# Dense products of a streaming encoder on weighted, not yet normalised x, with 1/rms of each token applied where the PSUM banks are emptied

## The chip, the cores and the metric

The program runs on one core of one Trainium2 chip, in one launch. The metric is the device time of an execution in microseconds (us). The kernel before takes 1638.14 us (median of three runs, 1638.13 to 1638.17). The core has a matrix engine (TensorE, PE in the rows), a vector engine (VectorE, DVE), a scalar engine (ScalarE, ACT), a general one (GpSimd, POOL) and a queue that issues DMAs (SyncE, SP). Each engine works through its own instructions in order, and semaphores hold them together.

## The reference

One layer is computed for two streams: 256 frames of a new prompt and 32 frames of a running one, 288 tokens in all, of 2048 channels. Everything starts from one combined projection of the normalised input:

```python
h = rmsnorm(x, norm1_g[l])           # x * rsqrt(mean(x*x) + eps) * g, per token
proj = h @ w_in[l]                   # 2048 x 14336
q, k, v, xb, yg, ga, gb = jnp.split(proj, splits, axis=-1)
o_a = sb_attention(q, k_all, v_all, q_offset)       # stick-breaking attention, 16 heads
xc, conv_new = causal_conv(xb, conv_prev[l], conv_w[l], conv_b[l])
h_seq, h_last = rg_lru(xc, h_prev[l], lru_wa[l], lru_ba[l], lru_wx[l], lru_bx[l], lru_lambda[l])
o_b = jax.nn.gelu(yg) * h_seq
mixed = jax.nn.sigmoid(ga) * (o_a @ w_pa[l]) + jax.nn.sigmoid(gb) * (o_b @ w_pb[l])
x = x + mixed @ w_o[l]
x = x + hmoe(rmsnorm(x, norm2_g[l]), ...)           # 4 groups of 4 experts, top 2 in the top group
```

`rg_lru` is a gated linear recurrence over the tokens of a channel: two gates from 128 x 128 block products of the convolved xc, then a scan. All values are float32, and K, V, the last three conv rows and the last recurrence state are returned too.

## The kernel before, in words

**Products.** Activations lie channel-major: a tile is 128 channels x 288 tokens. A dense weight comes as tiles of 128 output columns x 2048 inputs (1 MB), one `ring` buffer of four each, loaded by SP. Float32 products are made of three passes in a rounded float32: ACT copies a half tile to `wH` (the rounded upper part, `split`, L767 to L774), DVE subtracts it from the tile and gets `wL` (L1659 to L1665), and PE adds `wH` x `hH`, `wH` x `hL` and `wL` x `hH` for each of 16 input blocks (`tile_product`, L1206 to L1226): 48 matmuls a tile, into bank `acc[0]` or `acc[1]` in turn. The call `ahead` does both splits for the tile two places further on; there are four half buffers of `wH` and of `wL`, so a half is split when PE has done with the same half two tiles earlier.

**The start.** SP loads x token-major in four DMAs, half of the first weight tile, nine small DMAs of parameters, and the rest. ACT squares x and takes the root of the mean, DVE divides (`norm`, L1671 to L1683), PE turns the normalised x and the parameters into channels (L1187 to L1204), and ACT and DVE write `hH` and `hL` from the banks, with the gain of the norm applied there. PE runs matmuls of ones meanwhile.

**Stage 1, the recurrence (tiles 0 to 31).** For each of 16 blocks n of 128 channels there are two tiles, xb(n) and y(n). PE: xb(n), the two gate products of block n-1 (`gate_products`), y(n). ACT (`lru`, L818 to L841): split of xb(n+1), copy of xb(n) out of the bank to `xpad`, gate values `rg`, `ig`, `th`, `sq` of n-1, split of y(n+1), the rounding `oH` of the result of n-1, and the gelu of y(n), which frees bank `acc[1]`. POOL: the convolution of block n from `xpad` to `xc` (L687 to L704), 8 operations. DVE (`lru`, L1713 to L1730): a few columns, `wL` of xb(n+1), copies of the last conv rows (`states`), `recurrence(n-1)` (L1732 to L1758, from `t1` to `ob`), `wL` of y(n+1), `oL` of n-1 (`lower`). The first two blocks are written out ahead of the loop (`peeled`).

**Stage 2 to 4.** `gated`: 16 pairs of a gate tile and a w_pb tile; ACT takes the sigmoid of the gate tile straight from its bank (`gate_out`), DVE multiplies the other bank by it (`gate_add`). Then PE turns `states` to rows (L1270), ACT copies them and issues four DMAs. Attention: q, k and v tiles of 16 heads; ACT empties each bank (`take`, L910 to L918), and the three steps of the head before stand between the tiles. Then 16 gated pairs with w_pa and 16 tiles of w_o.

**The experts.** x comes again channel-major (`x_again`), is added to the last product, turned to tokens, routed, and 16 experts are streamed (192 MB).

The order of the work is written out by hand on every engine; there is no planner.

Of the kernel before, what the change touches and what calls it, by code (L numbers as in the profile page):

```python
# [22 lines left out]
P = 128  # L23
D = 2048
# [32 lines left out]
FIRST_LEAD = 3  # L57
# [66 lines left out]
C_N2, NP2 = 80, 96  # L124
FAR = 4096.0
NCONST, NCONST2 = 24, 13
NPARAM = 10
# [34 lines left out]
def build(nc, x_prompt, x_sample, x_channels, cache_kT, cache_v, state_conv, state_lru, norm1_g, w_in, conv_w,  # L162
          conv_b, lru_wa, lru_ba, lru_wx, lru_bx, lru_lambda, w_pa, w_pb, w_o, norm2_g,
          router_group_w, router_group_b, router_sub_w, router_sub_b, expert_w_up, expert_w_down,
          final_norm_g, y_prompt, y_sample, keysT, prompt_v, prompt_conv, prompt_lru,
          sample_v, sample_conv, sample_lru):
# [22 lines left out]
    eps_t = sb("eps_t", [TB, 1])  # L189
    warm = sb("warm", [TB, 4])  # L190
    prm = sb("prm", [P, P])
    prm2 = sb("prm2", [P, NP2])
    gup = sb("gup", [P, KT])
# [6 lines left out]
    br = sb("br", [TB, 20])  # L200
# [52 lines left out]
    prow = sb("prow", [P, P])  # L253
    prow2 = sb("prow2", [NP2, P])
# [6 lines left out]
    statesT = sb("statesT", [P, P])  # L261
# [5 lines left out]
    x0 = sb("x0", [TB, FT, D])  # L267
    xn0 = sb("xn0", [TB, FT, D])
# [91 lines left out]
    xT_v = x_channels.rearrange("f m p t -> p f m t")  # L360
    xp = x_prompt[0, 0:2 * TB, :].rearrange("(f p) d -> p f d", p=TB)
    xp_tail = x_prompt[0, 2 * TB:TP, :]
# [4 lines left out]
    wa_v = lru_wa[0].rearrange("n c d -> c n d")  # L367
    wx_v = lru_wx[0].rearrange("n c d -> c n d")
# [14 lines left out]
    def chan(a):  # L383

        return a.rearrange("r (n p) -> (r n) p", p=P)

    with ExitStack() as ctx:
# [11 lines left out]
        x_in = [sem(f"x_in{f}") for f in range(FT)]  # L399
# [9 lines left out]
        par_ps, par_ready, negh_ready = sem("par_ps"), sem("par_ready"), sem("negh_ready")  # L409
        ssq_ready, rms_ready, xn_ready = sem("ssq_ready"), sem("rms_ready"), sem("xn_ready")  # L410
        h_ps, hH_ready, h_ready = sem("h_ps"), sem("hH_ready"), sem("h_ready")
# [3 lines left out]
        x_again = sem("x_again")  # L415
# [7 lines left out]
        states_ps, states_ready = sem("states_ps"), sem("states_ready")  # L423
# [48 lines left out]

        block = ctx.enter_context(nc.Block())
# [3 lines left out]
        def _(sp):  # L477
# [695 lines left out]
        def _(pe):  # L1173
# [29 lines left out]
            for k in range(FIRST_LEAD):  # L1203
                first_turn(k)  # L1204
# [996 lines left out]
```

## Time and profile before

| | us |
|---|---|
| median of 3 runs | 1638.14 |
| the profiled execution | 1639.32 |
| its span, first to last instruction | 1637.5 |
| PE busy | 1580.5 |
| DVE busy | 707.6 |
| ACT busy | 627.8 |
| POOL busy | 141.3 |

The profiled execution spends 1.8 us outside its span. The table of busy time is an average over stages that have different limits; what a stage waits for is read from that stage. The times of the stages, read from the rows of single instructions: the first dense product starts at 19.8 us, stage 1 lasts to about 252, the gated tiles to 457, attention to about 827, the second gated pairs and w_o follow, and the stream of expert weights fills the rest.

### The profile page before, as it was taken

To read this page: it belongs to the slowest core of one execution; us is meant where nothing else is said; L and a number is where in the kernel's file an instruction comes from. 1 tells how busy PE (TensorE), PEld (TensorE's weight loads), DVE (VectorE), ACT (ScalarE), POOL (GpSimd) and SP (SyncE) were. 2 spreads that over 40 slices of the span, in tenths; PEclk is the share of its full clock that TensorE was granted. 3 is DMA by queue.
4 is the path that set the end of the run, shared out by engine and by line. 5 is a ranking of instruction groups with operands and counts; after the bars stand their busy time and mean duration, and the time that the engine had idled before them with its cause. 6 is when DMAs were issued, how large, how long until landed. Compare 5 with 4: busy or idle time off the path is not lost.

```text
span 1637.5 us, 27781 instructions
## 1 busy us (share of the span) xinstructions
PE 1580.5 (97%) x10825; PEld 1277.9 (78%) x10825; DVE 707.6 (43%) x1120; ACT 627.8 (38%) x1062; POOL 141.3 (9%) x193
## 2 busy tenths in 40 slices
PE   7999999999999999999999999999999999899896
PEld 7999999999999999999999999999533333333221
DVE  5888897434444544444444444654311110210111
ACT  6666666333344444444443333543211211301212
POOL 2544451000000000000000000000000000000000
PEclk9999999999999999999999999999999999999999
DMA  7344344443554455445444447685899999999995
GB/s 221 136 161 155 151 160 176 183 155 154 186 205 154 150 190 189 156 150 183 109 196 156 178 179 212 255 308 201 346 396 416 421 421 421 421 420 422 420 421 238
DMA packets 95545, 400.04 MB, mean 244 GB/s; under 512 B 26368, under 2 KB 45680, under 8 KB 50384
## 3 DMA queue, kind: packets, MB, share of 16 engines
q1 hardware_dynamic: 85312, 385.41, 62.1%
q0 software_dynamic: 2544, 8.85, 1.4%
q10 hardware_dynamic: 7616, 4.79, 0.9%
q8 instruction: 48, 0.79, 0.2%
q14 instruction: 25, 0.20, 0.0%
HBM read 389.51 MB, written 13.43 MB: 246 GB/s over the span
## 4 chain that ended last, share of the span: by engine, by line
PE 78%; DMA 10%; ACT 4%; issue 3%; DVE 3%; POOL 1%; SPq 0%; ACTq 0%; DVEq 0%; POOLq 0%
PE bank L1222 16%; PE bank L1224 16%; PE bank L1223 16%; PE bank L1435 14%; DMA raw<-in_expert_w_up 5%; DMA raw<-in_expert_w_down 4%; PE bank L1461 2%; PE bank L1397 2%; PE bank L1395 2%; PE bank L1396 2%; ACT wH L773 1%; PE bank L1326 1%; PE bank L1486 1%; ACT L839 1%; PE bank L1502 1%
## 5 line engine op out<-in xcount | busy, mean ns | idle before, releaser
L1222 PE MATMUL bank<-hH,wH 128*128 128x288 f32 x1792 | 538.4, 300 | 5.8 <-ACTq L841 2.6
L1224 PE MATMUL bank<-hH,wL 128*128 128x288 f32 x1792 | 531.3, 296 | 0.0
L1664 DVE TENSOR_TENSOR wL<-ring,wH 128x1024 fp32r<-128x1024 f32 x320 | 388.1, 1230 | 330.8 <-ACT wH L773 322.9
L1223 PE MATMUL bank<-hL,wH 128*128 128x288 f32 x1792 | 523.4, 292 | 0.0
L773 ACT ACTIVATE wH<-ring 128x1024 fp32r<-128x1024 f32 x319 | 334.5, 1057 | 478.1 <-PE bank L1224 436.1
L1222 PEld LDWEIGHTS bank<-hH,wH 128*128 128x128 f32 x1792 | 337.3, 188 | 12.4 <-issue 6.5
L1223 PEld LDWEIGHTS bank<-hL,wH 128*128 128x128 f32 x1792 | 341.7, 191 | 0.5 <-issue 0.2
L1224 PEld LDWEIGHTS bank<-hH,wL 128*128 128x128 f32 x1792 | 336.4, 188 | 0.0
L1435 PE MATMUL bank<-raw,hgs 128*64 128x512 f32 x1024 | 244.8, 602 | 20.6 <-DMA raw<-in_expert_w_up 14.8
L1435 PEld LDWEIGHTS bank<-raw,hgs 128*64 128x64 f32 x1024 | 65.4, 136 | 158.0 <-issue 103.1
L1222 PE MATMUL bank<-oH,wH 128*128 128x288 f32 x512 | 151.8, 296 | 0.4 <-DVE oL L1763 0.4
L1224 PE MATMUL bank<-oH,wL 128*128 128x288 f32 x512 | 151.8, 297 | 0.0
L1223 PE MATMUL bank<-oL,wH 128*128 128x288 f32 x512 | 149.3, 292 | 0.0
L1435 PE MATMUL bank<-raw,actT 128*64 128x512 f32 x512 | 124.1, 600 | 7.0 <-DMA raw<-in_expert_w_down 6.6
L2036 DVE SCALAR_TENSOR_TENSOR silu<-bank,es,silu 64x512 f32<-64x512 f32 x16 | 12.1, 756 | 205.0 <-ACT silu L1065 200.8
L1223 PEld LDWEIGHTS bank<-oL,wH 128*128 128x128 f32 x512 | 97.6, 191 | 0.0
L1222 PEld LDWEIGHTS bank<-oH,wH 128*128 128x128 f32 x512 | 96.2, 188 | 1.0 <-DVE oL L1763 0.7
L1224 PEld LDWEIGHTS bank<-oH,wL 128*128 128x128 f32 x512 | 95.9, 187 | 0.0
L1435 PEld LDWEIGHTS bank<-raw,actT 128*64 128x64 f32 x512 | 33.4, 136 | 78.2 <-issue 60.8
L1065 ACT ACTIVATE silu<-bank,es 64x512 f32<-64x512 f32 x16 | 10.9, 681 | 185.3 <-PE bank L1435 185.2
L1397 PE MATMUL bank<-hH,wL 128*128 128x288 f32 x256 | 75.8, 296 | 0.0
L1395 PE MATMUL bank<-hH,wH 128*128 128x288 f32 x256 | 75.7, 296 | 0.0
(312 smaller groups left out, 1457.0 us busy)
## 6 DMA issues: line engine op xcount, KB each, us to landing
raw<-in_expert_w_up SPq DMA_DIRECT2D x128, 1024.0 KB, 26.7
ring<-in_w_in SPq DMA_DIRECT2D x111, 1024.0 KB, 5.2
raw<-in_expert_w_down SPq DMA_DIRECT2D x64, 1024.0 KB, 27.0
ring<-in_w_pb SPq DMA_DIRECT2D x16, 1024.0 KB, 6.8
ring<-in_w_pa SPq DMA_DIRECT2D x16, 1024.0 KB, 6.9
ring<-in_w_o SPq DMA_DIRECT2D x16, 1024.0 KB, 5.2
kcT<-in_cache_k SPq DMA_DIRECT2D x16, 256.0 KB, 2.7
cV<-in_cache_v SPq DMA_DIRECT2D x16, 256.0 KB, 3.0
```

Source lines behind the costliest of these rows:

```text
L773: a.activation(wH[2 * (slot % 2) + half][:, :, :], ring[slot][:, 8 * half:8 * half + 8, :], ACT.Copy).then_inc(hi_ready, 1)
L839: a.activation(gy[:, :], acc[1][:, 0:T], ACT.Gelu_apprx_tanh).then_inc(gy_ready, 1)
L1222: pe.matmul(dst, hi, rH[:, k, :], start=(k == 0), stop=False)
L1223: pe.matmul(dst, hi, rL[:, k, :], start=False, stop=False)
L1224: ins = pe.matmul(dst, lo, rH[:, k, :], start=False, stop=(k == KT - 1))
L1326: pe.matmul(ov[:, TP:T], cV[:, b, kb, :], pS[:, kb * TS:(kb + 1) * TS], start=(kb == 0), stop=False, skip_group_check=True)
L1395: pe.matmul(dst, hi, hH[:, k, :], start=(k == 0), stop=False, skip_group_check=True)
L1396: pe.matmul(dst, hi, hL[:, k, :], start=False, stop=False, skip_group_check=True)
L1397: ins = pe.matmul(dst, lo, hH[:, k, :], start=False, stop=(k == KT - 1), skip_group_check=True)
L1435: ins = pe.matmul(dst[c * ES:(c + 1) * ES, :], w, raw[slot][:, 1024 * half + 512 * c:1024 * half + 512 * (c + 1)], start=first, stop=last)
L1461: return pe.matmul(dst.rearrange("p (e s) -> p e s", e=count), xs[0:CAP, c:c + 2 * P - 1:2], R[:, first:first + count, 0, :].bitcast(F32), ...
L1664: v.tensor_tensor(lo[:, :, :], ring[slot][:, 8 * half:8 * half + 8, :], hi[:, :, :].bitcast(F32), ALU.subtract).then_inc(lo_ready, 1)
```

## The change

x is loaded channel-major alone, in four quarters of four channel blocks. As a quarter lands, ACT and DVE write `hH` and `hL` of x times the gain of the norm, without 1/rms; no transposes stand ahead of the first product. The sum of squares of a token is made beside this: POOL squares two quarters, ACT the two others, POOL adds them up, and PE sums over the channels with a matrix of ones (`sum_squares`), placed in the third tile, xb(1). ACT takes the root, DVE the reciprocal `rb`, which holds 1/rms of each token in every partition. Each bank of a dense product is multiplied by `rb` when it is emptied: xb on POOL, after ACT's copy (`xpad` times `rbp`); y, q, k, v and the gates on DVE, where ACT emptied them before. The first four tiles go to four banks of their own (0, 1, 6, 7), as `rb` is not there yet. All parameters come packed in one DMA on ACT's queue, the gate weights of a block in one, the router weights in one; the states go out as they lie, in one DMA, without the turn.

```diff
+            x_quarter(0)
+            sp.dma_start(tile_of(0)[:, 0:D // 2], w_in_v[:, COL["xb"], 0:D // 2]).then_inc(half_in, 16)
+            x_quarter(1)
+            x_quarter(2)
+            sp.dma_start(tile_of(0)[:, D // 2:], w_in_v[:, COL["xb"], D // 2:]).then_inc(ring_in[0], 16)
+            x_quarter(3)
...
+            own = Steps(pool, sumsq_s)
+            for q in range(2):
+                pool.wait_ge(x_in[q], 16)
+                own.step(pool.tensor_tensor(sqx[:, q, :], x0[:, q, :], x0[:, q, :], ALU.mult))
+            own.settle()
+            own.link(pool.tensor_tensor(sqx[:, 0, :], sqx[:, 0, :], sqx[:, 1, :], ALU.add))
+            for q in range(2, QUARTERS):
+                pool.wait_ge(square_ready, q - 1)
+                own.link(pool.tensor_tensor(sqx[:, 0, :], sqx[:, 0, :], sqx[:, q, :], ALU.add))
+            own.step(pool.tensor_tensor(sqx[:, 0, 0:2 * T], sqx[:, 0, 0:2 * T], sqx[:, 0, 2 * T:4 * T], ALU.add))
...
+            pool.wait_ge(rb_ready, 1)
+            pool.tensor_copy(rbp[:, HIST:HIST + TP], rb[:, 0:TP]).then_inc(rb_ready, 1)
...
+                    st.link(pool.tensor_tensor(xpad[:, :], xpad[:, :], rbp[:, :], ALU.mult))
...
+            def upper_x(q):
+
+                for k in range(QK * q, QK * (q + 1)):
+                    a.activation(hH[:, k, :], x_tile(k), ACT.Copy, scale=gain_col(k)).then_inc(hH_ready, 1)
...
+            ahead(T_LRU, 4, 0, 0)
+            a.wait_ge(sumsq_ps, 1)
+            a.activation(root[:, :], tr[0][:, 0:T], ACT.Sqrt, bias=eps_p[:, :], scale=1.0 / D)\
+             .then_inc(rms_ready, 1)
...
-                    a.wait_ge(half_done, 2 * (tile + 2))
-                    a.activation(gy[:, :], acc[1][:, 0:T], ACT.Gelu_apprx_tanh).then_inc(gy_ready, 1)
-                    a.wait_ge(gy_ready, n + 1)
-                    a.sem_inc(acc_used[1], 1)
+                    a.wait_ge(yraw_ready, n + 1)
+                    a.activation(gy[:, :], gy[:, :], ACT.Gelu_apprx_tanh).then_inc(gy_ready, 1)
...
-                a.wait_ge(half_done, 2 * (base + 2 * m + 1))
+                a.wait_ge(graw_ready, m + m0 + 1)
                 need(a, mix_ready, m + m0)
-                a.activation(sg[:, :], acc[0][:, 0:T], ACT.Sigmoid).then_inc(sg_ready, 1)
...
+                a.activation(sg[:, :], graw[:, :], ACT.Sigmoid).then_inc(sg_ready, 1)
...
-            a.wait_ge(states_ps, 1)
-            a.activation(statesT[:, :], tr[0][:, 0:P], ACT.Copy).then_inc(states_ready, 1)
...
+            a.dma_start(last_states, states[:, :]).then_inc(st_out, 16)
...
+            ahead(T_LRU, 4, 0, 0)
+            v.wait_ge(rms_ready, 1)
+            v.reciprocal(rb[:, :], root[:, :]).then_inc(rb_ready, 1)
...
-                    v.wait_ge(xb_ready, 2 * n + 2)
+                    v.wait_ge(conv_s, CONV_STEPS * n + 1)
                     v.tensor_copy(states3[:, 0:3, ds(n, 1)], xpad[:, TP:TP + HIST]).then_inc(tails_ready, 1)
...
                     if prev:
                         lower(n - 1)
+                    v.wait_ge(half_done, 2 * (T_LRU + 2 * n + 2))
+                    v.tensor_tensor(gy[:, :], lru_banks[2 * b + 1 if first else 1][:, 0:T], rb[:, :], ALU.mult)\
+                     .then_inc(yraw_ready, 1)
+                    v.wait_ge(yraw_ready, n + 1)
+                    v.sem_inc(acc_used[1], 1)
...
+            def gate_raw(base, m, m0):
+
+                v.wait_ge(half_done, 2 * (base + 2 * m + 1))
+                need(v, sg_ready, m + m0)
+                v.tensor_tensor(graw[:, :], acc[0][:, 0:T], rb[:, :], ALU.mult).then_inc(graw_ready, 1)
+                v.wait_ge(graw_ready, m + m0 + 1)
+                v.sem_inc(acc_used[0], 1)
...
             recurrence(KT - 1, 1)
+            gate_raw(T_PB, 0, 0)
             lower(KT - 1)
...
                         ahead(T_ATT, 12, i, 3 * j + c)
+                        v.wait_ge(half_done, 2 * (T_ATT + 3 * head + c + 1))
...
+                        v.tensor_tensor(dst[:, j % 2, :], acc[(3 * j + c) % 2][:, 0:T], rb[:, :], ALU.mult)\
+                         .then_inc(qkv_ready, 1)
```

Two places of stage 1 show how the order changes. The first is DVE's turn of one block in the loop; numbers behind `wL` are buffers, and the rows of the recurrence between `t` and `ob` are left out. Before:

```order
L1718 COPY cw<-prm 128x5
...
L1664 TENSOR_TENSOR wL_115<-ring_109,wH_111 128x1024 [waits hi_ready]
...
L1723 REGISTER_ALU [waits xb_ready]
L1723 COPY states<-xpad 128x3
...
L1738 TENSOR_SCALAR t_82<-th 128x291 [waits xc_ready,th_ready]
...
L1755 TENSOR_TENSOR ob<-gy,hs 128x256 [waits gy_ready]
...
L1664 TENSOR_TENSOR wL_117<-ring_110,wH_113 128x1024 [waits hi_ready]
...
L1763 TENSOR_TENSOR oL<-ob,oH 128x288
```

The same turn of DVE in the changed kernel, to the first row of the next block:

```order
L1698 COPY cw<-prm_all 128x5
...
L1648 TENSOR_TENSOR wL_112<-ring_106,wH_108 128x1024 [waits hi_ready]
...
L1704 REGISTER_ALU [waits conv_s]
L1704 COPY states<-xpad 128x3
...
L1726 TENSOR_SCALAR t_79<-th 128x291 [waits xc_ready,th_ready]
...
L1743 TENSOR_TENSOR ob<-gy,hs 128x256 [waits gy_ready]
...
L1648 TENSOR_TENSOR wL_114<-ring_107,wH_110 128x1024 [waits hi_ready]
...
L1751 TENSOR_TENSOR oL<-ob,oH 128x288
...
L1715 TENSOR_TENSOR gy<-bank,rb 128x288 [waits half_done]
...
L1698 ISA [waits yraw_ready,xc_ready]
```

The emptying of y stands at the end of DVE's turn, behind the recurrence, both `wL` halves and `oL`, and the `states` copies wait for POOL's multiplication (`conv_s`) where they waited for ACT's copy.

The second place is ACT at the end of the same turn, from `oH` to the first split of the next block. Before:

```order
L859 ACTIVATE oH<-ob 128x288
...
L839 ACT_TABLE_LOAD
L839 ACTIVATE gy<-bank 128x288 [waits half_done]
...
L773 ISA [waits gy_ready]
...
L773 ACTIVATE wH_111<-ring_107 128x1024 [waits half_done]
```

And in the changed kernel:

```order
L871 ACTIVATE oH<-ob 128x288
...
L853 ACT_TABLE_LOAD
L853 ACTIVATE gy<-gy 128x288 [waits yraw_ready]
...
L787 ACTIVATE wH_108<-ring_104 128x1024 [waits half_done]
```

The gelu reads what DVE wrote, and the split of the next xb tile stands behind it.

## Rows read from the trace of the kernel before

**Rows 1.** The page: busy time by engine; the chain that ended last, by engine.

```profile
PE 1580.5 (97%) x10825; PEld 1277.9 (78%) x10825; DVE 707.6 (43%) x1120; ACT 627.8 (38%) x1062; POOL 141.3 (9%) x193
...
PE 78%; DMA 10%; ACT 4%; issue 3%; DVE 3%; POOL 1%; SPq 0%; ACTq 0%; DVEq 0%; POOLq 0%
```

**Rows 2.** Busy time by stretch: from:to, length, busy by engine, PE clock, DMA.

```profile
60.00:116.00 56.00, 56.00 (x412) 55.10 (x411) 48.57 (x84) 37.49 (x55) 27.78 (x32) 1.00 0.44 159
116.00:252.00 136.00, 133.42 (x960) 128.28 (x959) 121.28 (x209) 94.36 (x138) 67.09 (x77) 1.00 0.43 162
```

**Rows 3.** Timeline of ACT, one block of stage 1: start, length, [idle before <-releaser].

```profile
171.73 0.45 ACT L859 ACTIVATE oH<-ob 128x288 f32 x1 [3.55 <-DVEq L1757]
172.19 1.28 ACT L839 ACT_TABLE_LOAD   x1
173.49 0.41 ACT L839 ACTIVATE gy<-bank 128x288 f32<-128x288 f32 x1
174.42 2.01 ACT L773 ACTIVATE wH<-ring 128x1024 fp32r<-128x1024 f32 x2 [0.52 <-ACT gy L839]
...
178.03 0.63 ACT L851 ACTIVATE th<-rg,negh 128x291 f32<-128x291 f32 x1
```

**Rows 4.** Timeline of DVE in the same block.

```profile
171.79 2.36 DVE L1664 TENSOR_TENSOR wL<-ring,wH 128x1024 fp32r<-128x1024 f32 x2 [0.24 <-DVE ob L1756]
174.07 0.45 DVE L1763 TENSOR_TENSOR oL<-ob,oH 128x288 f32 x1
...
175.51 2.36 DVE L1664 TENSOR_TENSOR wL<-ring,wH 128x1024 fp32r<-128x1024 f32 x2 [0.84 <-ACT wH L773]
...
178.70 0.62 DVE L1738 TENSOR_SCALAR t<-th 128x291 f32<-128x291 f32 x1 [0.20 <-ACT th L851]
...
185.84 0.19 DVE L1756 TENSOR_TENSOR ob<-gy,hs 128x32 f32<-128x32 f32 x1
```

**Rows 5.** Timeline of POOL in the same block.

```profile
176.94 1.46 POOL L697 TENSOR_TENSOR xc<-xpad,cw 128x291 f32<-128x291 f32 x1 [6.87 <-ACT xpad L827]
178.48 0.67 POOL L698 TENSOR_TENSOR ct<-xpad,cw 128x291 f32<-128x291 f32 x1
```

**Rows 6.** Timeline of PE: first matmul of y(2), of y(15), of tile 34.

```profile
62.63 0.51 PE L1222 MATMUL bank<-hH,wH 128*128 128x288 f32 x1
...
245.29 0.39 PE L1222 MATMUL bank<-hH,wH 128*128 128x288 f32 x1 [0.54 <-ACTq L841]
...
266.34 0.40 PE L1222 MATMUL bank<-hH,wH 128*128 128x288 f32 x1 [0.44 <-ACTq L870]
```

**Rows 7.** Timeline of DVE, last recurrence (POOL idle) and first gated bank.

```profile
261.85 0.31 DVE L1738 TENSOR_SCALAR t<-th 128x291 f32<-128x291 f32 x1 [0.22 <-ACT th L851]
262.19 1.98 DVE L1739 RECIPROCAL rc<-t 128x291 f32<-128x291 f32 x1
...
267.18 0.18 DVE L1756 TENSOR_TENSOR ob<-gy,hs 128x32 f32<-128x32 f32 x1
...
279.75 0.46 DVE L1783 TENSOR_TENSOR mixed<-bank,sg 128x288 f32<-128x288 f32 x1 [4.03 <-PE bank L1224]
```

**Rows 8.** Timeline of the start, all engines, to the first gate product.

```profile
6.77 1.91 ACT L782 ACTIVATE xn<-x 96x2048 f32<-96x2048 f32 x1 [3.64 <-DMA x<-in_x_prompt]
...
18.62 1.67 ACT L811 ACTIVATE hH<-bank,prm 128x288 fp32r<-128x288 f32 x4 [0.35 <-PE bank L1193]
...
36.57 2.83 DVE L1664 TENSOR_TENSOR wL<-ring,wH 128x1024 fp32r<-128x1024 f32 x2
...
46.50 0.98 PE L1243 MATMUL bank<-xc,gate_w 128*128 128x291 f32 x2 [1.81 <-POOL xc L703]
```

**Rows 9.** Timelines of PE and DVE: first q tile; last head's weights and transposes.

```profile
458.73 0.40 PE L1222 MATMUL bank<-hH,wH 128*128 128x288 f32 x1 [1.20 <-ACT statesT L903]
...
839.34 0.38 DVE L1845 SCALAR_TENSOR_TENSOR wS<-sgS,restS,rS 128x160 f32<-128x160 f32 x1
...
839.52 0.59 PE L1311 MATMUL bank<-ident,wP 128*128 128x128 f32 x3
```

More of the change, by code:

```diff
@@ L56 @@
 PU, PD = KT // 2, FM
-FIRST_LEAD = 3
 EARLY, EARLY_FROM = 8, 6
@@ L260, in build @@
     states = sb("states", [P, P])
-    statesT = sb("statesT", [P, P])
+    graw = sb("graw", [P, T])
     sg = sb("sg", [P, T])
@@ L397, in build @@
         dnb, upb, work = bank[4:6], bank[6], bank[7]
-        x_in = [sem(f"x_in{f}") for f in range(FT)]
+        x_in = [sem(f"x_in{q}") for q in range(QUARTERS)]
+        half_in = sem("half_in")
         par_in, gain_in = sem("par_in"), sem("gain_in")
@@ L586, in _ @@
                     sp.wait_ge(mixsplit_ready, 4)
-                    sp.wait_ge(x_again, 48)
+                    for f in range(FT):
+                        sp.wait_ge(x_in[f], 32)
                 if 0 <= n < EARLY:
@@ L804, in _ @@
-            own.settle()
-            a.wait_ge(par_ready, 1)
-            for k in range(KT):
-                if k == 5:
-                    a.wait_ge(ring_in[0], 16)
-                    split(0, 0, 1, (1,))
-                a.wait_ge(h_ps, k + 1)
-                a.activation(hH[:, k, :], bank[4 + k % 4][:, 0:T], ACT.Copy,
-                             scale=prm[:, C_N1 + k:C_N1 + k + 1]).then_inc(hH_ready, 1)
+            for q in (1, 2):
+                a.wait_ge(x_in[q], 16)
+                upper_x(q)
@@ L813, in _ @@
+            a.wait_ge(ring_in[0], 16)
+            split(0, 0, 1, (1,))
+            a.wait_ge(x_in[3], 16)
+            upper_x(3)
             split(1, 1, 1)
+            for q in range(2, QUARTERS):
+                a.activation(sqx[:, q, :], x0[:, q, :], ACT.Square).then_inc(square_ready, 1)
             own.link(a.activation(lz[:, 0, :], prm2[:, C_LAM:C_LAM + KT], ACT.Abs))
             a.activation(lz[:, 1, :], lz[:, 0, :], ACT.Exp, scale=-1.0).then_inc(par_ready, 1)
+            ahead(T_LRU, 4, 0, 0)
@@ L821, in lru @@
                     tile = T_LRU + 2 * n
-                    ahead(T_LRU, 4, i, 2 * b)
+                    first = isinstance(n, int)
+                    src = lru_banks[2 * b if first else 0]
+                    if not (first and n == 0):
+                        ahead(T_LRU, 4, i, 2 * b)
                     a.wait_ge(half_done, 2 * (tile + 1))
@@ L901, in _ @@
             gates(T_PB, 0, 0)
[L902 to L918 removed]
+            a.wait_ge(ob_ready, KT)
+            a.dma_start(last_states, states[:, :]).then_inc(st_out, 16)
             def store_keys(b, head):
@@ L1226, in tile_product, with sum_squares @@
                         ins.then_inc(half_done, 1)
+            def sum_squares():
+                pe.wait_ge(sumsq_s, SUMSQ_STEPS)
+                for c in range(2):
+                    ins = pe.matmul(tr[0][:, 0:T], ones32[:, :], sqx[:, 0, c * T:(c + 1) * T],
+                                    start=(c == 0), stop=(c == 1))
+                ins.then_inc(sumsq_ps, 1)
             def lru(i):
@@ L1902, in _ @@
                 if m == 0:
-                    v.wait_ge(x_again, 48)
+                    for f in range(FT):
+                        v.wait_ge(x_in[f], 32)
                 v.wait_ge(half_done, 2 * (T_WO + m + 1))
```

323 lines of the change are left out of this document (147 added, 176 removed).

## The prediction

> **What bounds the kernel now.** I read the page first, then the windows by stage, then the timelines of ACT, DVE, POOL and PE in stage 1, last the stretches where the change takes something away. The page says PE: 97% busy, 78% of the chain that ended last [rows 1]. That is an average. From 60 to 116 us PE has no idle time at all; from 116 to 252 us it is busy 133.4 of 136 us while DVE is busy 121.3 [rows 2], 89% of the stretch, and the PE rows wait on ACT's release of the y bank [rows 6]. So stage 1 is bound by PE only at first and then by a ring through DVE and ACT. The ring can be read in one block: `ob` of the block before ends 0.24 us ahead of 171.79, at 171.55 [rows 4]; ACT rounds it (171.73), loads the gelu table, runs the gelu at 173.49, then splits the next xb tile from 174.42 [rows 3]; DVE's `wL` follows at 175.51; ACT's `th` ends at 178.66 and DVE starts the recurrence at 178.70, which ends at 186.03 [rows 3, 4]. That turn takes 14.48 us, and the mean over the 13 blocks from y(2) at 62.63 to y(15) at 245.29 is 14.05 [rows 6]. PE has slack of about half a microsecond in such a turn, so whatever lengthens the ring lengthens the kernel, block by block. The later stages are PE's or the expert stream's, and shift as a whole.
>
> **Stage 1, the ring.** The change moves the emptying of y from ACT, where it stood straight behind `oH`, to the end of DVE's turn, and puts the gelu, and with it ACT's split of the next xb tile, behind that. I call E(n) the end of DVE's multiplication for y(n) and follow the turn to E(n+1):
> - E to the gelu, 0.08, and its 0.41; then the gap to the split, 0.52 in the row shown with a wait that goes away [rows 3], taken at 0.3: `wH` starts at 0.8.
> - `wL` starts 1.09 behind `wH` (174.42 to 175.51) and two halves take 2.36 [rows 3, 4]: they end at 4.25.
> - From there to `t` it was 0.83 (177.87 to 178.70, with the `states` copies between) [rows 4]: 5.1. The copies now wait for POOL's new multiplication. POOL began 2.52 behind `wH` [rows 3, 5], so at 3.3; an operation of this width takes 0.67 free and 1.46 beside `wL` [rows 5], so it ends at 4.0 to 4.8, and `t` comes at 5.1 to 5.6. I take 5.3.
> - The recurrence, `t` to the end of `ob`: 7.33 beside the convolution [rows 4], 5.5 with POOL idle (261.85 to 267.36) [rows 7]. POOL's work starts about as early before `t` as now and is one operation longer, so I take 7.0, near the first.
> - `ob` to the end of `oL`: 2.97 (171.55 to 174.52) [rows 4]. The multiplication from the bank: 0.46 as the gated bank took [rows 7], with 0.02 between: 3.45.
>
> The sum is 5.3 + 7.0 + 3.45 = 15.75; 15.7 is used. The same sum from the lower ends is 5.1 + 5.5 + 3.45 = 14.05, from the upper ends 5.6 + 7.35 + 3.45 = 16.4. What the move costs is visible in one difference: `ob` to gelu was 1.94 us (171.55 to 173.49) [rows 3, 4] and is now 3.45 + 0.08. PE does not hide it: y(n+1) can start only when its bank is free at E(n). A block is 96 matmuls of its tiles and four passes of the gates; 412 matmuls filled 56 us [rows 2], so it holds 13.6 us of PE work, and PE idles some 2 us a block, in one piece. A slower clock after such a pause would cost nothing until those 13.6 us grow past 15.7. From E(1), which releases y(2), to E(14), which releases y(15), are 13 turns: 13 x 15.7 = 204.1 against 182.7 [rows 6]: **+21.4 us**.
>
> **The start.** Products no longer wait for all of x, the norm and the transposes. But four tiles ahead there is a new chain. ACT: table 1.28, 16 `hH` at 0.42 (1.67 for four) [rows 8], four half splits at 1.0, two squares of 1152 columns at 1.1 (by width from 2.01 for 2 x 1024) [rows 3]: 14.2 us from about 5.6, when a quarter of 590 KB is in (768 KB took to 6.77) [rows 8], plus some 4 us of waiting for the last quarter and the second tile: 24. POOL: two more additions of 1152 columns and one of 576, 2.65 + 2.65 + 1.3 by width from 0.67 for 291 [rows 5]: 30. Two float32 products 1.0, the root 0.45, the reciprocal 1.98 [rows 7]: 33.5. Two small copies (1 us), the multiplication and the eight operations of the convolution at 0.67 to 1.46 [rows 5], 9.6 at their mean: xc(0) at 44, when the gate product of block 0 can run (46.50 before) [rows 8]. Then columns 0.25, `wL` 2.8 beside POOL [rows 8], `states` 0.7, `wL` 2.4, the recurrence 7, `oL` and y 0.9: E(1) at 58. POOL and DVE read x and weights at once here, and both grow: an operation of POOL from 0.67 to 1.46 [rows 5], two `wL` from 2.36 to 2.83 [rows 4, 8]. For five wide operations on POOL I add 3: E(1) at 61, within 54 and 66. y(2) started at 62.63 [rows 6]: **-1.6 us** (-8.6 to +3.4). What PE does early (two tiles more by the first gate product) is given back waiting for E(1).
>
> The Trainium skill, SBUF — State Buffer, section "Who interferes with whom", says more: an operation of VectorE with two inputs in SBUF and one of GpSimd that reads SBUF exclude each other for the whole of the operation. By that rule DVE would stand for most of five operations of 2.65 us, E(1) would lie near 66, and the total 5 us above mine. The growth of both in the rows fits it, but shows only about half of it on DVE's side.
>
> **The hand-over to the gated tiles.** Tile 34 needs bank 0, which DVE now frees after the last recurrence: from E(15) 0.8 and 1.05 to the first `wH` half, 1.8 to `th`, 5.5 for the recurrence with POOL idle [rows 7], 0.46 for the bank, 0.2 between: 9.8. From y(15) to tile 34 that is 15.7 + 9.8 - 0.1 = 25.4 against 21.05 [rows 6]: **+4.4 us**.
>
> **The rest.** The turn of `states` and the wait on ACT's copy go: the first q tile comes 1.20 + 0.27 earlier [rows 9]: **-1.5**. In the gated pairs and in attention DVE's multiplication replaces ACT's reading; a bank is free some 1.4 us later, but PE returns to it a tile (6.3 us) later; DVE is under half busy there. What covers them is that tile, and nothing is counted. At the end of attention there is no cover: ACT's sigmoid of the gate tile now waits for DVE's `wL` and multiplication, and the last head's sigmoids stand behind it, about 1.9 us later. `wS` ended at 839.72 just as PE's transposes ran (839.52, three in 0.59) [rows 9]: **+1.9**. The packed loads lie beside PE work in both kernels: 0 (within 0.5).
>
> Sum: -1.6 + 21.4 + 4.4 - 1.5 + 1.9 = +24.6 us on the profiled 1639.3 (span 1637.5), which lies 1.2 above the median; on 1638.1 it gives **1662.7 us**.
>
> **Rivals.**
> - *The ring does not grow.* `t` comes early and the recurrence runs free of POOL: 14.05 a turn. For it: 5.5 us in rows 7. Against: the convolution is one operation longer and starts no later before `t`. Then -1.6 + 0 + 2.7 (the hand-over with this turn) - 1.5 + 1.9 = +1.5: 1639.6. Chance 0.08.
> - *The other side: faster.* DVE and ACT overlap so well that PE bounds every block, 13.6 a turn, and x lands fast, E(1) at 54: -8.6 - 5.9 + 2.3 - 1.5 + 1.9 = -11.8: 1626.3. With E(1) at 54 it decides from turns under 14.4 us on, with E(1) at 61 from under 13.9 (14 turns count, the hand-over's among them). For it: PE ran 62 to 116 us without a gap [rows 2]. Against: the split of the next xb stands behind the gelu, so DVE waits 1.9 us for it in every turn, and that wait lies in the ring. Chance 0.06.
> - *The sum of squares comes late*: POOL's wide operations take twice their free time, `rb` comes at 40 and E(1) at 66. Total +29.6: 1667.7. For it: 1.46 in rows 5. Against: the last additions wait for ACT's two squares, so POOL's first three operations have 18 us. Chance 0.14.
>
> **How the numbers follow.** The forecast has 0.72. Its own range is 1651 to 1674 (turns of 15.1 to 16.2, E(1) within 3 us). The range 1643 to 1678 holds it and the late sum, and nearly reaches the ring that does not grow. 0.2% of this kernel is 3.3 us, about what a measurement can tell from no change. Slower: 0.72 + 0.14 + 0.03 of the first rival, where E(1) is late = 0.89; same: 0.04 of it; faster: 0.06 and 0.01 of it.
>
> **What would show it.** In the profile after: ACT's gelu waiting on DVE's y row in each block, blocks spaced 15.1 to 16.4 us, PE waiting about 2 us ahead of each y tile on DVE; the first product near 11 us; y(2) near 61; no wait on `statesT`; a wait of PE near the last head's transposes. Blocks spaced under 14.2 us would make the prediction wrong; so would an E(1) ahead of 50.

## The result and the profile after

The changed kernel takes 1667.01 us (median of 4 runs, 1666.69 to 1667.19) where the kernel before takes 1638.16: a ratio of 1.0173 (1.0162 to 1.0185), 28.9 us slower. The forecast was 1662.7, with a range of 1643 to 1678. The profiled execution has a span of 1664.6 against 1637.5, so 27.1 us lie between the two traces; the rest is how each profiled execution stands to its median.

The page of the changed kernel, busy time by engine and the chain that ended last by engine, against [rows 1]:

```profile
PE 1585.1 (95%) x10676; PEld 1278.1 (77%) x10676; DVE 746.5 (45%) x1211; ACT 607.6 (37%) x1004; POOL 179.5 (11%) x219
...
PE 70%; DMA 10%; DVE 9%; issue 6%; POOL 2%; ACT 2%; DVEq 1%; POOLq 0%; ACTq 0%
```

PE is busy for 4.6 us more, but its part of the chain falls from 78% to 70% and DVE's rises from 3% to 9%: most of the 27.1 us went into waiting. Where, PE's timeline tells (start, length, [idle before <-releaser]): the first matmul of y(2), of y(15) and of tile 34, which answer to [rows 6], the sum of squares, the last gate product, and the last head's transposes, which answer to [rows 9]:

```profile
36.79 1.13 PE L1205 MATMUL bank<-sqx,ones 128*128 128x288 f32 x4
...
65.10 0.60 PE L1194 MATMUL bank<-hH,wH 128*128 128x288 f32 x1 [1.04 <-DVEq L1718]
...
265.77 0.40 PE L1194 MATMUL bank<-hH,wH 128*128 128x288 f32 x1 [1.64 <-DVEq L1718]
...
277.10 0.76 PE L1228 MATMUL bank<-xc,gate_w 128*128 128x291 f32 x2 [0.75 <-POOL xc L717]
289.91 0.61 PE L1194 MATMUL bank<-hH,wH 128*128 128x288 f32 x1 [2.81 <-DVEq L1760]
...
864.45 0.44 PE L1295 MATMUL bank<-ident,wP 128*128 128x128 f32 x2
865.99 0.33 PE L1295 MATMUL bank<-ident,wP 128*128 128x128 f32 x1 [1.10 <-DVE wS L1843]
```

Against 62.63, 245.29, 266.34 and 839.52 before [rows 6, 9], the changed kernel is 2.5 us behind at y(2), 20.5 at y(15), 23.6 at tile 34, 24.9 at the last head and 27.1 at the end. So the start costs 2.5, the ring 18.0 (13 turns of 15.44 instead of 14.05), the hand-over 3.1, the stretch to the last head 1.4 and what lies behind it 2.2.

PE's waits from 0 to 300 us (line, releaser, us in total, times, longest):

```profile
PE bank L1194 <- DVEq L1718: 18.2, 13, 1.7
PE bank L1194 <- DVE wL L1648: 5.8, 3, 3.9
PE bank L1228 <- POOL xc L717: 5.4, 3, 3.5
...
PE bank L1194 <- DVEq L1760: 2.8, 1, 2.8
```

L1718 is where DVE releases the bank of y: thirteen waits of at most 1.7 us are the ring. One block of it, on DVE and then on ACT, answers to [rows 3, 4]:

```profile
157.15 0.45 DVE L1715 TENSOR_TENSOR gy<-bank,rb 128x288 f32<-128x288 f32 x1
...
159.16 2.36 DVE L1648 TENSOR_TENSOR wL<-ring,wH 128x1024 fp32r<-128x1024 f32 x2 [0.65 <-ACT wH L787]
162.33 0.17 DVE L1704 COPY states<-xpad 128x3 f32 x1 [0.81 <-POOL xpad L706]
...
162.98 0.30 DVE L1726 TENSOR_SCALAR t<-th 128x291 f32<-128x291 f32 x1
...
169.69 0.18 DVE L1744 TENSOR_TENSOR ob<-gy,hs 128x32 f32<-128x32 f32 x1
170.11 2.36 DVE L1648 TENSOR_TENSOR wL<-ring,wH 128x1024 fp32r<-128x1024 f32 x2 [0.24 <-DVE ob L1744]
172.38 0.45 DVE L1751 TENSOR_TENSOR oL<-ob,oH 128x288 f32 x1
172.75 0.45 DVE L1715 TENSOR_TENSOR gy<-bank,rb 128x288 f32<-128x288 f32 x1
```

```profile
157.64 0.44 ACT L853 ACTIVATE gy<-gy 128x288 f32<-128x288 f32 x1 [1.44 <-DVE gy L1715]
158.07 2.01 ACT L787 ACTIVATE wH<-ring 128x1024 fp32r<-128x1024 f32 x2
```

The multiplication ends at 157.60 and again at 173.20, 15.60 us later. ACT stands with its table loaded for 1.44 us until DVE has multiplied y, and only then splits the next xb tile; DVE waits 0.65 us for that split and 0.81 for POOL.

At the start, DVE and then POOL:

```profile
7.22 1.81 DVE L1659 SCALAR_TENSOR_TENSOR hL<-x,prm_all,hH 128x288 fp32r<-128x288 f32 x4 [7.22 <-ACT hH L798]
...
11.99 5.91 DVE L1659 SCALAR_TENSOR_TENSOR hL<-x,prm_all,hH 128x288 fp32r<-128x288 f32 x8
...
18.96 7.76 DVE L1659 SCALAR_TENSOR_TENSOR hL<-x,prm_all,hH 128x288 fp32r<-128x288 f32 x4
...
32.59 2.35 DVE L1648 TENSOR_TENSOR wL<-ring,wH 128x1024 fp32r<-128x1024 f32 x2
38.50 1.95 DVE L1688 RECIPROCAL rb<-root 128x288 f32<-128x288 f32 x1 [3.56 <-ACT root L822]
```

```profile
18.48 5.87 POOL L668 TENSOR_TENSOR sqx<-sqx 128x1152 f32<-128x1152 f32 x2 [3.91 <-ACT sqx L817]
24.43 1.51 POOL L669 TENSOR_TENSOR sqx<-sqx 128x576 f32<-128x576 f32 x1
```

The same four `hL` operations take 1.81 us at first and 7.76 beside POOL's additions. One by one, three of them take 2.92, 2.87 and 1.66 us and end at 21.88, 24.66 and 26.25; the POOL operations beside them end at 21.55, 24.35 and 25.94. PE waited for the last `hL` rows, in the middle of its first tile, and from there it had no pause up to the sum of squares at 36.79:

```profile
26.31 0.61 PE L1194 MATMUL bank<-hH,wH 128*128 128x288 f32 x1 [0.92 <-DVE hL L1659]
```

### The profile page after: what moved, and what is told of

Same layout as the page of the kernel before. It is cut to its first block, busy times and chain, and to the rows that moved or that the text cites. A ratio compares the mean times of both kernels' runs of the same rounds, so it can differ in the third digit from the quotient of the medians.

```text
span 1664.6 us, 27597 instructions
## 1 busy us (share of the span) xinstructions
PE 1585.1 (95%) x10676; PEld 1278.1 (77%) x10676; DVE 746.5 (45%) x1211; ACT 607.6 (37%) x1004; POOL 179.5 (11%) x219
## 4 chain that ended last, share of the span: by engine, by line
PE 70%; DMA 10%; DVE 9%; issue 6%; POOL 2%; ACT 2%; DVEq 1%; POOLq 0%; ACTq 0%
PE bank L1194 14%; PE bank L1196 14%; PE bank L1195 14%; PE bank L1419 13%; DMA raw<-in_expert_w_up 7%; DMA raw<-in_expert_w_down 3%; PE bank L1445 2%; PE bank L1381 2%; PE bank L1379 2%; PE bank L1380 2%; DVE wL L1648 2%; POOL xpad L706 2%; DVE rc L1727 1%; DVE hL L1659 1%; DVE hs L1739 1%
## 5 line engine op out<-in xcount | busy, mean ns | idle before, releaser
L1196 PE MATMUL bank<-hH,wL 128*128 128x288 f32 x1792 | 535.1, 299 | 0.0
L1194 PEld LDWEIGHTS bank<-hH,wH 128*128 128x128 f32 x1792 | 340.9, 190 | 39.1 <-DVE wL L1648 29.6
L1195 PEld LDWEIGHTS bank<-hL,wH 128*128 128x128 f32 x1792 | 345.4, 193 | 0.2
L1196 PEld LDWEIGHTS bank<-hH,wL 128*128 128x128 f32 x1792 | 339.8, 190 | 0.0
L1419 PE MATMUL bank<-raw,hgs 128*64 128x512 f32 x1024 | 245.3, 603 | 20.6 <-DMA raw<-in_expert_w_up 14.1
L1061 ACT ACTIVATE silu<-bank,es 64x512 f32<-64x512 f32 x16 | 10.9, 681 | 185.1 <-PE bank L1419 185.1
```

The costliest lines, as they stand in the source:

```text
L1194: pe.matmul(dst, hi, rH[:, k, :], start=(k == 0), stop=False)
L1195: pe.matmul(dst, hi, rL[:, k, :], start=False, stop=False)
L1196: ins = pe.matmul(dst, lo, rH[:, k, :], start=False, stop=(k == KT - 1))
L1419: ins = pe.matmul(dst[c * ES:(c + 1) * ES, :], w, raw[slot][:, 1024 * half + 512 * c:1024 * half + 512 * (c + 1)], start=first, stop=last)
```

## The experiments

Each run is one edit to the changed kernel unless it says otherwise. A turn below is the mean of ten, from the gate product of block 4 to that of block 14; in the changed kernel they stand at 109.01 and 262.98, 15.40 a turn; in the kernel before at 102.89 and 243.62, 14.07.

**1. y emptied early.** In DVE's `lru`:

```diff
                     if prev:
                         recurrence(n - 1, 1 - b)
+                    v.wait_ge(half_done, 2 * (T_LRU + 2 * n + 2))
+                    v.tensor_tensor(gy[:, :], lru_banks[...][:, 0:T], rb[:, :], ALU.mult).then_inc(yraw_ready, 1)
+                    v.wait_ge(yraw_ready, n + 1)
+                    v.sem_inc(acc_used[1], 1)
                     if not first:
                         ahead(T_LRU, 4, i, 2 * b + 1)
                     if prev:
                         lower(n - 1)
-                    v.wait_ge(half_done, 2 * (T_LRU + 2 * n + 2))
...
-                    v.sem_inc(acc_used[1], 1)
```

> One edit to the changed kernel: in each block DVE's multiplication that empties y(n) stands straight behind the recurrence of block n-1, ahead of the split of the next y tile and of oL. Theory (the ring grew because the gelu and ACT's next xb split stand behind an emptying that DVE does last in its turn, 3.35 us behind ob): ob to the gelu falls from 3.4 to about 0.6 us, DVE then has its two splits in one piece, turns fall from 15.4 to between 13.6 (PE's work) and 14.1, and the time to 1645 to 1651 us. Rival (the turn is set by POOL's added multiplication, which the states copies and so the recurrence wait for, and by POOL beside the recurrence): turns stay at 15.0 or more, 1661 us or more.

1645.47 us, 21.5 less than the changed kernel. The gate products of blocks 4 and 14 on PE, and one turn's end on DVE:

```profile
106.64 0.65 PE L1228 MATMUL bank<-xc,gate_w 128*128 128x291 f32 x2
...
247.14 0.65 PE L1228 MATMUL bank<-xc,gate_w 128*128 128x291 f32 x2
```

```profile
190.53 0.46 DVE L1711 TENSOR_TENSOR gy<-bank,rb 128x288 f32<-128x288 f32 x1 [0.24 <-DVE ob L1744]
```

A turn is 14.05 us: the whole growth of the ring is gone, although DVE still does the multiplication and POOL its own. The theory holds. One detail does not: the gelu comes 1.9 us behind `ob`, not 0.6, as ACT's table load of 1.28 stands between. The turn lies at the upper end of the theory's 13.6 to 14.1. The hand-over gained with it: tile 34 starts at 271.18 behind a pause of 1.11.

**2. ACT empties y again.** In ACT's `lru`, with DVE's multiplication and release of y taken out:

```diff
-                    a.wait_ge(yraw_ready, n + 1)
-                    a.activation(gy[:, :], gy[:, :], ACT.Gelu_apprx_tanh).then_inc(gy_ready, 1)
+                    a.wait_ge(half_done, 2 * (tile + 2))
+                    a.activation(gy[:, :], lru_banks[...][:, 0:T], ACT.Gelu_apprx_tanh).then_inc(gy_ready, 1)
+                    a.wait_ge(gy_ready, n + 1)
+                    a.sem_inc(acc_used[1], 1)
```

> The emptying of y alone undone: ACT's gelu reads the y bank itself, behind oH, and ACT frees the bank; 1/rms on y is left out, everything else stays as changed. Theory (place of the emptying): ob to gelu is 1.9 us again instead of 3.4, turns 14.0 to 14.3, time 1648 to 1653 us. Rival (POOL's multiplication sets the turn): turns 15.0 or more, 1661 us or more. If both share it, turns of 14.5 to 14.9.

1652.11 us, the middle of two executions of 1650.36 and 1653.86; turns of 14.31 (108.10 to 251.22). That is the upper end of the theory. The kernel leaves out 1/rms on y, so DVE also has 0.45 us less to do in a turn; where the 0.24 over the 14.07 of the kernel before comes from was not followed up.

**3. Without POOL's multiplication.**

```diff
-                    st.link(pool.tensor_tensor(xpad[:, :], xpad[:, :], rbp[:, :], ALU.mult))
...
-                    v.wait_ge(conv_s, CONV_STEPS * n + 1)
+                    v.wait_ge(xb_ready, 2 * n + 2)
```

> POOL's multiplication of the padded xb row by 1/rms is left out (so xb goes unscaled into the convolution and the states), and the states copies wait for ACT's copy as before; y is still emptied at the end of DVE's turn. Theory (place of the emptying carries most of the growth, the multiplication the rest): turns 14.4 to 14.9, the start some 2 to 3 us earlier, time 1651 to 1659 us. Rival 1 (POOL's multiplication carries all): turns 14.0 to 14.2, 1645 to 1649 us. Rival 2 (it carries nothing): turns 15.2 or more, 1662 us or more.

The kernel leaves out 1/rms on xb. 1661.25 us, 5.8 less than the changed kernel, of which 1.4 are at the start (y(2) at 63.71; with the start unchanged it stands at 65.10, and at 65.26 and 66.03 in runs 5 and 11); turns of 15.18 (107.19 to 259.02). The theory's 14.4 to 14.9 is missed, and rival 2 is nearer: the multiplication costs 0.2 us a turn. DVE's rows show how:

```profile
189.13 0.64 DVE L1703 COPY states<-xpad 128x3 f32 x1
189.68 0.16 DVE L1704 COPY states<-xpad 128x3 f32 x1
190.04 0.62 DVE L1725 TENSOR_SCALAR t<-th 128x291 f32<-128x291 f32 x1 [0.20 <-ACT th L862]
```

The copies wait no more, but `t` now waits for `th`: it starts 4.74 us behind the end of y's multiplication (185.30) instead of 5.38. And the recurrence takes 7.32 us (190.04 to 197.36) instead of 6.89. POOL's convolution now begins 1.76 us ahead of `t` instead of 0.61, so it meets other rows of the recurrence; that this is the reason was not tested. Of 0.64 gained, 0.43 are lost again.

**4. The start without POOL.** POOL's `sqx` lines go, ACT squares all four quarters, and PE adds all sixteen, ahead of its second tile:

```diff
-            for q in range(2, QUARTERS):
+            for q in range(QUARTERS):
                 a.activation(sqx[:, q, :], x0[:, q, :], ACT.Square).then_inc(square_ready, 1)
...
-                for c in range(2):
-                    ins = pe.matmul(tr[0][:, 0:T], ones32[:, :], sqx[:, 0, c * T:(c + 1) * T], ...)
+                for k in range(KT):
+                    ins = pe.matmul(tr[0][:, 0:T], ones32[:, :], sqx[:, k // QK, ...], ...)
```

> The start alone: POOL's squares and additions go. ACT squares all four quarters (two more of 1.1 us), and PE adds them in sixteen float32 products with the ones tile, ahead of its second tile. Theory (POOL's wide operations hold DVE off: four hL rows took 7.76 us beside them): four hL rows take 1.8 to 2.4 us throughout, the last ends near 19 instead of 26.7, the root comes at 29 to 32 instead of 37.96, the first gate product at 42 to 45 instead of 50.3, E(1) at 57 to 60 instead of 64.9, time 1659 to 1662 us. Rival (the input transfers at 400 GB/s slow DVE, or ACT paces it): hL rows stay at 5 us or more for four or end at their old time, the gate product at 48 or later, 1665 us or more.

1656.15 us, 10.9 less, more than the theory gave. DVE and PE:

```profile
10.78 3.52 DVE L1650 SCALAR_TENSOR_TENSOR hL<-x,prm_all,hH 128x288 fp32r<-128x288 f32 x8
...
15.35 1.80 DVE L1650 SCALAR_TENSOR_TENSOR hL<-x,prm_all,hH 128x288 fp32r<-128x288 f32 x4
...
28.21 1.95 DVE L1679 RECIPROCAL rb<-root 128x288 f32<-128x288 f32 x1 [0.29 <-ACT root L811]
```

```profile
19.72 7.92 PE L1195 MATMUL bank<-sqx,ones 128*128 128x288 f32 x32
...
56.63 0.39 PE L1183 MATMUL bank<-hH,wH 128*128 128x288 f32 x1 [1.64 <-DVEq L1709]
```

`hL` is back at 0.45 an operation while x lands as before (a quarter in 7.1 us at the median, 7.2 in the changed kernel), so it was not the transfers. `rb` starts 10.3 us earlier and y(2) 8.5. Turns stay at 15.40: start and ring are separate costs. The run changes two things, POOL's work and the place of the sum in PE's order; run 6 parts them.

**5. The hand-over.**

```diff
-                column(0, 1, [(6, late)] if late else ())
+                column(0, 1, [(7, late)] if late else ())
...
+            gate_raw(T_PB, 0, 0)
             ahead(T_PB, 4, 0, 0, (0,))
             recurrence(KT - 1, 1)
-            gate_raw(T_PB, 0, 0)
```

> The hand-over alone: DVE empties the bank of the first gated tile (its product ends at 280.7) ahead of the last recurrence instead of behind it, and PE takes up the last channel of the tile beside it one step later (7 for 6). Theory (the pause of 2.81 us costs its length and, since PE alone sets the time from there on, again the slower clock behind it, 234 matmuls against 254 in the same 33.66 us, some 2.7 us): pause under 0.5 us, granted clock 1.00 in the 34 us behind it, time 1661 to 1662.5 us. Rival (the clock fell for the pauses of 1.6 us of the blocks ahead, whatever the hand-over does): only the pause comes back, clock there stays near 0.91, 1664 to 1665 us.

1662.24 us, 4.8 less, for a pause of 2.81; what is left of it is a wait of 0.39 on `oL`. The 33.66 us behind tile 34's start in the kernel before and in the changed kernel, and the latter's stretch in this run (from:to, length, PE and PEld busy with their counts, then DVE, ACT, POOL, clock, DMA share, GB/s):

```profile
266.34:300.00 33.66, 33.66 (x254) 33.66 (x255) 17.11 (x22) 13.69 (x16) 0.00 (x0) 1.00 0.42 157
```

```profile
289.91:323.57 33.66, 33.66 (x234) 33.66 (x235) 16.22 (x18) 13.15 (x15) 0.00 (x0) 0.91 0.35 129
```

```profile
289.91:323.57 33.66, 33.20 (x249) 32.87 (x249) 18.31 (x20) 13.78 (x15) 0.00 (x0) 1.00 0.48 186
```

PE reads 100% busy in the changed kernel too, but with 20 matmuls fewer than before: at 0.133 us each, their spacing at full clock, that is 2.7 us that no row of waits shows. The 0.91 is a mean: the granted clock is 0.50 (1.2 GHz) from the first matmul behind the pause to 295.9 us and 1.00 (2.4 GHz) from there. In this run the clock is full and the theory's price is met.

**6. Idle work on POOL**, on top of run 4, into space that nothing reads:

```diff
+            for q in range(2):
+                pool.wait_ge(x_in[q], 16)
+                own.step(pool.tensor_tensor(mixed[...], x0[:, q, :], x0[:, q, :], ALU.mult))
...
+            for q in range(2, QUARTERS):
+                pool.wait_ge(square_ready, q + 1)
+                own.link(pool.tensor_tensor(mixed[...], mixed[...], sqx[:, q, :], ALU.add))
```

> The start of the run with squares on ACT and sums on PE, with POOL's five wide operations put back as idle work: the same widths, written to space that nothing reads. Nothing in the program needs them. Theory (POOL's wide operations hold DVE off by themselves): eight hL rows take 5 us or more (3.52 without), DVE's split halves beside the additions 3 us or more for two (2.35), the root and E(1) come 1.5 to 4 us later, time 1658 to 1661 us. Rival (the gain of that run came from the shorter chain of the sum alone): DVE's rows as without them, time within 1 us of 1656.

1660.96 us: 4.8 of the 10.9 come back, and y(2) stands at 61.26. So of the 8.5 us that run 4 gained at y(2), POOL's idle operations take 4.6 back, though its additions begin at 20.67 here and at 18.48 in the changed kernel; the other 3.8 stay with the sum's new place in PE's order. POOL, then DVE:

```profile
20.67 7.60 POOL L669 TENSOR_TENSOR mixed<-mixed,sqx 128x1152 f32<-128x1152 f32 x2 [7.24 <-ACT sqx L818]
```

```profile
7.29 3.66 DVE L1662 SCALAR_TENSOR_TENSOR hL<-x,prm_all,hH 128x288 fp32r<-128x288 f32 x4 [7.29 <-ACT hH L799]
10.87 3.64 DVE L1651 TENSOR_TENSOR wL<-ring,wH 128x1024 fp32r<-128x1024 f32 x1
14.44 3.51 DVE L1662 SCALAR_TENSOR_TENSOR hL<-x,prm_all,hH 128x288 fp32r<-128x288 f32 x8
...
22.99 2.63 DVE L1675 TENSOR_SCALAR hb<-prm_all 128x32 f32<-128x32 f32 x1
...
26.02 2.29 DVE L1679 TENSOR_TENSOR lz<-lz 128x16 f32<-128x16 f32 x1
```

The theory's place is missed (the eight `hL` were not the ones held) but its mechanism is plain: an operation on 32 columns, 0.18 us in run 4, takes 2.63, and one on 16 columns 2.29 for 0.18. They end at 25.62 and 28.31; POOL's two additions, looked at singly, end at 25.58 and 28.27. So these rows stand until POOL's operation is over.

**7 and 8. All together.** Run 7 has the edits of 1, 4, 5 and 11; run 8 also moves the `states` copies in DVE's `lru`:

```diff
-                    v.wait_ge(conv_s, CONV_STEPS * n + 1)
-                    v.tensor_copy(states3[:, 0:3, ds(n, 1)], xpad[:, TP:TP + HIST]).then_inc(tails_ready, 1)
...
                     if prev:
                         lower(n - 1)
+                    v.wait_ge(conv_s, CONV_STEPS * n + 1)
+                    v.tensor_copy(states3[:, 0:3, ds(n, 1)], xpad[:, TP:TP + HIST]).then_inc(tails_ready, 1)
```

> Four edits together: y emptied straight behind the recurrence, squares on ACT with sums on PE, the hand-over's bank emptied ahead of the last recurrence, and at the end of attention the last head's sigmoids and scans ahead of the gate tile's emptying. Theory (the four costs are separate stretches and add): 1667.0 - 21.5 - 10.9 - 1 to 4 (the pause that the first edit leaves is 1.1) - 1 = 1629 to 1633 us, faster than the kernel before. Rival (the earlier start is lost again, since turns that PE bounds or the clock swallow it): 1636 us or more.

> The run of the four edits, and the states copies, which wait for POOL's multiplication of the padded xb, moved behind oL at the end of DVE's turn, so that the recurrence waits only for th. Theory (with y early, that wait of 0.8 and the copies' 0.6 are what keeps a turn at 14.05 over PE's 13.6): turns 13.6 to 13.8, 3 to 6 us less than the four edits, 1624 to 1629 us. Rival (DVE's work as a whole, 13.0 of 14.05 busy, or POOL's convolution sets the turn): turns stay at 14.0, no gain over the four edits within 1 us.

1634.85 us, a ratio to the kernel before of 0.9975 (0.9966 to 0.9984), and 1633.11, 0.9965 (0.9951 to 0.9978): both beat both kernels, run 8 by 33.9 us and 5.6 us. Over the kernel before, that is a third of a per cent. Run 7 falls 2 us short of its expectation: y(2) comes at 55.98, 8.6 us ahead of run 1, but a turn is 14.15 instead of 14.05, so a microsecond is lost in the ring, and run 1 had taken most of the hand-over already. Run 8's theory fell: turns of 14.08 (98.22 to 239.02), not 13.6 to 13.8. What holds a turn at 14.05 to 14.15 in these runs stays open; from 100 to 270 us PE's only waits of any number in run 7 are ten on `wL`, 2.4 us in all.

**9 and 10. The clock behind the hand-over.** ACT's root is computed three times more (run 9) or seven (run 10):

```diff
+            for _ in range(3):
+                own.link(a.activation(root[:, :], tr[0][:, 0:T], ACT.Sqrt, bias=eps_p[:, :], scale=1.0 / D))
             a.activation(root[:, :], tr[0][:, 0:T], ACT.Sqrt, bias=eps_p[:, :], scale=1.0 / D)\
```

> The changed kernel with ACT's root computed three more times before it is released, so that rb and everything after it comes about 2 us later and nothing else is changed. It asks what the clock behind the hand-over goes by: the same pause of 2.8 us was followed by a granted clock of 0.91 in one run (234 matmuls in 33.66 us), 0.95 in the start run (243 in 33.7) and 1.00 in the run with idle POOL work (255 in 33.7). Theory A (it goes by the pause itself): pause 2.8 us, clock behind it 0.91 again, time 1667.0 + 2 = 1669 us. Theory B (it goes by where in time the pause falls): another clock between 0.91 and 1.00 behind the same pause, and a time that is not 2 us later, 1666.5 to 1668.5 us.

> The same with the root computed seven more times, about 4.6 us later. Theory A: pause 2.8 us, clock 0.91, 1671 to 1672 us. Theory B: a clock that differs from that of the run with three more or of the changed kernel, 1668.5 to 1671 us.

1667.19 and 1670.47 us. Tile 34 starts at 291.99 and 295.05, 2.08 and 5.14 later, behind the same pause (2.79 and 2.81); but the same length from there on has 243 matmuls instead of 234. Run 9:

```profile
292.00:325.66 33.66, 33.66 (x243) 33.66 (x244) 16.82 (x18) 13.14 (x15) 0.00 (x0) 0.95 0.37 138
```

So theory A falls: the pause alone does not set the clock, and of 2 us of delay the nine matmuls gave 1.2 back; the time grew by 0.2, and the rest is within the spread of run 9's executions (1666.47 to 1667.74). Theory B is not settled: its times fit, but 3, 4, 9, 10 and 11, whose pauses lie at five different times, all show 0.95. And run 11 executes the changed kernel's own instructions up to the last head, so the program alone does not choose.

**11. The last head**, on ACT and on DVE:

```diff
-            gate_out(T_PA, 0, KT)
             att1(H - 1, 1, H // 2 - 1)
+            gate_out(T_PA, 0, KT)
...
-            gate_raw(T_PA, 0, KT)
             att1(H - 1)
+            gate_raw(T_PA, 0, KT)
```

> The end of attention alone: the last head's sigmoids on ACT and its scans on DVE stand ahead of the emptying of the gate tile and its sigmoid, as their results are what PE waits for. Theory (that order is the whole of the 1.1 us wait): no wait on wS, time 1665.5 to 1666.2 us. Rival (the wait only moves, to the gate tile's bank or the pair's sum): 1666.7 to 1667.3 us.

1665.39 us (1665.10 to 1666.31); no wait on `wS` is left, and PE is busy throughout from 864 to 925 us. As the clock behind the hand-over was 0.95 in this profile (0.91 in that of the changed kernel), of the 1.6 us only the 1.1 of the wait can be put down to the edit.

## Why the prediction was right, and where it missed

The sign and the place were right: most of the loss is the ring, and it grows because y is emptied last in DVE's turn with the gelu and ACT's split behind it (runs 1 and 2). Of the signs named, the blocks (15.20 and 15.60 us), the gelu's wait for DVE's row and the wait at the last head came; y(2) near 61 did not (65.10), and PE's wait ahead of a y tile is 1.2 to 1.7 us, not about 2. The sum was 24.6 against 27.1 in the traces. Two steps failed in it, and the size is partly luck: against the forecast the start is 4.1 higher, the ring 3.4 lower, the hand-over 1.3 lower, the stretch behind it 2.9 higher and the rest 0.3 higher.

- **The ring**, +21.4 forecast, +18.0 measured. In the block shown: E to the split 0.47 (0.8 in the working; the gelu's row now overlaps the split's, without the gap of 0.3), to `wL` 1.09, to `t` 3.82 (5.38 from E, 5.3 forecast), the recurrence 6.89 (7.0), `ob` to the bank's release 3.33 (3.45): 15.60, near the 15.7 used. The block of the other parity takes 15.2, and the working had read one parity alone, the longer one in the kernel before (14.48 there against a mean of 14.05): 0.3 us a turn make the 3.4. The multiplication on POOL, for which the working left 0 to 0.5, costs 0.2 (run 3).
- **The start**, -1.6 forecast, +2.5 measured. This step failed, by 4.1 us. POOL was early (its last operation ended at 25.94, I said 30), and ACT had its two squares at 19.39 (I said 24). What I missed is in "two float32 products 1.0" directly behind POOL: they stand inside PE's third tile. DVE was held by POOL for some 8 us (7.76 + 5.91 for rows of 1.8 and 3.5), so PE stood for the last `hL` rows until 26.31. Then it had the rest of the first tile, the whole second and a quarter of the third ahead of the products, the first of it at a granted clock of 0.57 (26 to 30 us). So the products ran at 36.79, 10.9 us behind POOL's last operation, and `rb` was done at 40.45 instead of 33.5. (`wL` of the third tile, on DVE behind the `hL` rows and the `lz` chain, was ready at 34.94; PE did not wait for it.) From there to E(1) at 64.9 it is 24.4 us; I had 27.5. The "3 us for five wide operations" was charged where POOL grows; the price lay on DVE, and behind it in PE's order. The rival of the late sum named `rb` at 40 and E(1) at 66 and was nearer here, but gave POOL's lateness as the cause.
- The Trainium skill, SBUF — State Buffer, section "Who interferes with whom", says that a VectorE operation with two inputs in SBUF and a GpSimd one that reads SBUF exclude each other for its whole length. This case agrees: run 6 shows a row with two inputs standing for 2.29 us instead of 0.18. (The row of 2.63 has one input, and it stood as well.) By that rule E(1) was to lie near 66; it lies at 64.9, in part by luck, as the way there led through PE's order, which the working by that rule did not have. I took about half of the hold, from [rows 4, 8], where two splits grew from 2.36 to 2.83 beside POOL. Taken singly, they are 1.22, as without POOL, and 1.70: one of the two met POOL's operation and the other did not. By the rule and the measured turn the total would have been 24.6 + 5 - 3.4 = +26.2.
- **The hand-over**, +4.4 forecast, +3.1 measured (24.1 us from y(15) against 25.4): the turn ahead of it was 15.2 instead of 15.7, and from E(15) at 280.76 to tile 34 it was 9.2 instead of 9.8. What failed is what stands behind it: I held that a slower clock after a pause costs nothing, which was argued for the ring only. At tile 34 there is no ring, PE sets the time, and the slower clock cost 20 matmuls, 2.7 us; the sum has no term for it. In the ring the argument held: behind y(2) the clock stood at half at first (0.50 from 66 to 69 us), yet from y(2) to the gate product of block 3 the changed kernel takes 28.97 us (65.10 to 94.07) and run 4, at full clock, 28.71 (56.63 to 85.34).
- **The states**, -1.5, as forecast: no wait on `statesT` is left. The first q tile starts at 483.50, 193.6 us behind tile 34 instead of 192.4: the 2.7 just named less the 1.5. To the last head it is +1.4, within 0.2 of that.
- **The last head**, +1.9 forecast, 1.10 measured. Behind it, net, another 1.1 us is lost; a wait of 0.6 on `hL` is new there, and the rest was not followed up.
- Turns of 15.44 exclude the rival of a ring that does not grow, and the faster one, which needed turns under 14.4 at the best.

## What to carry to other kernels

When a bank's emptying moves to another engine, look at its place in that engine's order before its length: 0.45 us of work cost 1.35 us a block as the last thing in a turn and nothing as the first thing behind the recurrence. Where blocks alternate between two lengths, read a ring in both. Price POOL's wide operations on DVE, row by row, and follow a new chain through every engine's program order, not only through its data. Behind a pause of PE, count matmuls in equal windows: a slower clock shows no wait.

## What the runs showed of the hardware

- In these rows POOL's operations do not slow DVE's, they hold them: 2.63 us for an operation of 0.18 (run 6), 7.76 for four of 0.45, each held row ending within 0.4 us of POOL's operation. It works both ways: of the two additions on POOL in run 6, the first took 4.91 us with DVE's splits (20.72 to 23.07) in its time, the second 2.69.
- The same pause of PE, 2.8 us at the hand-over, was followed by a granted clock of 0.91, 0.95 or 1.00 over the next 33.66 us (234, 243 and 254 matmuls) in kernels that differ only at the start, in the ring or far behind it. Without the pause (run 5) and behind pauses of 1.11 (run 1) and 2.19 (run 2) it was 1.00. What chooses between the three was not found; they lie up to 2.7 us apart, so differences below that between two variants are read with care.
